# A two-layer decoder trunk: another order of attention scores in the mixers, and no zero matmuls there

**Profile.** The page is one execution under the profiler, slowest core; times in us unless marked ns, Lnnn a source line. Parts: engine busy times, 40 slices in busy tenths (PEclk is TensorE's granted clock), DMA queues, the critical chain, the costliest instruction groups (busy, mean ns, idle before and its releaser), DMA issues.

```text
span 1454.2 us, 19188 instructions
## 1 busy us (share of the span) xinstructions
PE 1429.9 (98%) x6856; PEld 1185.8 (82%) x6856; DVE 1141.7 (79%) x941; ACT 945.4 (65%) x834; POOL 57.6 (4%) x81
## 2 busy tenths in 40 slices
PE   7999999999999999999999999999999999999998
PEld 5878888888878888888888888888888888888886
DVE  4576555556576788898888888889888898888887
ACT  5365343435554677777777777777777777777774
POOL 3021000000010000000000000000000000000000
PEclk9999999999999999999999999999999999999999
DMA  9728665655514599999999999999999999999994
GB/s 365 223 66 261 203 199 177 199 177 170 190 59 139 193 379 366 361 396 373 338 378 380 372 365 395 371 316 401 372 376 385 369 384 325 389 375 359 412 391 153
DMA packets 194939, 440.06 MB, mean 303 GB/s; under 512 B 7241, under 2 KB 9537, under 8 KB 194769
## 3 DMA queue, kind: packets, MB, share of 16 engines
q1 hardware_dynamic: 191088, 426.41, 80.3%
q0 software_dynamic: 3808, 13.08, 3.9%
HBM read 433.17 MB, written 6.29 MB: 302 GB/s over the span
## 4 chain that ended last, share of the span: by engine, by line
PE 97%; DVE 2%; issue 1%; DMA 0%; SPq 0%; ACT 0%; DVEq 0%
PE bank L392 30%; PE bank L394 29%; PE bank L393 29%; PE bank L1587 2%; PE bank L1536 1%; DVE wlo L359 1%; PE bank L1332 1%; PE bank L1361 1%; PE bank L1708 1%; PE bank L1709 1%; PE bank L1452 0%; PE bank L1463 0%; PE bank L1672 0%; PE bank L1399 0%; PE bank L1324 0%
## 5 line engine op out<-in xcount | busy, mean ns | idle before, releaser
L359 DVE TENSOR_TENSOR wlo<-raw,whi 128x2048 fp32r<-128x2048 f32 (+1 forms) x404 | 922.0, 2286 | 212.2 <-ACT whi L354 211.8
L354 ACT ACTIVATE whi<-raw 128x2048 fp32r<-128x2048 f32 (+1 forms) x404 | 773.4, 1915 | 396.9 <-PE bank L394 386.1
L392 PE MATMUL bank<-whi,xTh 128*128 128x512 f32 (+1 forms) x1360 | 535.0, 393 | 4.8 <-issue 3.4
L394 PE MATMUL bank<-whi,xTl 128*128 128x512 f32 (+1 forms) x1360 | 527.7, 388 | 0.0
L393 PE MATMUL bank<-wlo,xTh 128*128 128x512 f32 (+1 forms) x1360 | 526.9, 387 | 0.0
L392 PEld LDWEIGHTS bank<-whi,xTh 128*128 128x128 f32 x1360 | 256.2, 188 | 58.0 <-issue 4.1
L394 PEld LDWEIGHTS bank<-whi,xTl 128*128 128x128 f32 x1360 | 255.9, 188 | 53.6
L393 PEld LDWEIGHTS bank<-wlo,xTh 128*128 128x128 f32 x1360 | 256.5, 189 | 50.0
L392 PE MATMUL bank<-whi,gTh 128*128 128x512 f32 x544 | 212.6, 391 | 0.0
L394 PE MATMUL bank<-whi,gTl 128*128 128x512 f32 x544 | 211.8, 389 | 0.0
L393 PE MATMUL bank<-wlo,gTh 128*128 128x512 f32 x544 | 211.7, 389 | 0.0
(11 more groups left out here) (233 smaller groups left out, 547.5 us busy)
## 6 DMA issues: line engine op xcount, KB each, us to landing
raw<-in_expert_w SPq DMA_DIRECT2D x336, 1024.0 KB, 7.1
raw<-in_ffn_w SPq DMA_DIRECT2D x42, 1024.0 KB, 5.0
raw<-in_w_in SPq DMA_DIRECT2D x16, 1024.0 KB, 5.2
raw<-in_w_out SPq DMA_DIRECT2D x8, 1024.0 KB, 8.6
big<-in_cmp_w POOLq DMA_DIRECT2D x4, 1024.0 KB, 8.9
ct<-in_consts SPq DMA_DIRECT2D x1, 1381.0 KB, 14.7
raw<-in_w_in SPq DMA_DIRECT2D x2, 560.0 KB, 17.8
x<-in_x SPq DMA_DIRECT2D x1, 1024.0 KB, 4.9
```

The source lines that it names most:

```text
L354: nc.scalar.activation(u.hi[:, 0:n], u.raw[:, 0:n], ACT.Copy).then_inc(s_hi, 1)
L359: nc.vector.tensor_tensor(u.lo[:, 0:n], u.raw[:, 0:n], u.hi[:, 0:n].bitcast(F32), ALU.subtract).then_inc(s_lo, 1)
L392: nc.tensor.matmul(o, xh, wh, start=start, stop=False)
L394: return nc.tensor.matmul(o, xl, wh, start=False, stop=stop)
```

**Starting point.**

- median of three runs: 1456.37 us
- the profiled execution: 1455.99 us, span 1454.2 us
- PE busy: 1429.9 us (98%)
- DVE, ACT, POOL busy: 1141.7 us (79%), 945.4 us (65%), 57.6 us (4%)
- share of PE in the chain that ended last: 97%
- zero matmuls (L1361), both mixers and the router: 47, median 397 ns
- mean granted TensorE clock: 0.996

**Computes.**

```python
def hybrid_mixer(hn, ...):
    proj = hn @ w_in                                   # 1024 x 2188
    ya = nsa_mixer(q, k_cmp, v_cmp, k_sel, v_sel, k_win, v_win, gates, ...)
    yb = sgu_mixer(u, v, ...); yc = pool_mixer(pin, ...); yd = shortconv_mixer(bg, cg, hin, ...)
    y = rms_norm(stack([ya, yb, yc, yd]), out_g)       # each 256 wide
    return y @ w_out                                   # 1024 x 1024
def nsa_mixer(...):                                    # 4 heads of 64
    p_c = softmax(mask(q @ kc)) * valid_c; o_c = p_c @ vc     # 15 compressed keys
    o_s = softmax(mask(q @ k_sel)) @ v_sel             # all 4 blocks of 64 are within the top 16
    o_w = softmax(mask(q @ k_win)) @ v_win             # causal; the window of 512 covers all
    return gates[0] * o_c + gates[1] * o_s + gates[2] * o_w
for layer in range(2):
    x = x + hybrid_mixer(rms_norm(x), ...)
    x = x + (swiglu if layer == 0 else moe_swiglu)(rms_norm(x), ...)   # d_ff 3584; top 2 of 8 experts
```

**Change tried.** On DVE, the scores of round 1 go ahead of the compressed scores, those of round 2 behind them, and those of round 3 into round 1's wait; the rest of W_out's second unit goes from round 0 to behind round 3. On ACT, the exponentials of rounds 1 and 2 go ahead of the compressed exponentials and of the copy of the turned compressed probabilities. On PE, the scores of round 3 go between the products of rounds 0 and 1, the compressed transposes behind the product of round 1, and the transposes of round 2 ahead of the compressed product. The 17 zero matmuls of each mixer are gone; the 13 at the router stay.

```diff
 ACT, mixer
+                probs(1)
                 act.wait_ge(cs_in, L + 1)
                 nc.scalar.activation(scc[:], scc[:], ACT.Exp).then_inc(cs_exp, 1)
-                probs(1)
                 copy_probs(1)
+                probs(2)
                 act.wait_ge(cT_psum, L + 1)
                 nc.scalar.copy(pcT[:].rearrange("p t q -> p (t q)"), bank[0][:, 0:NT * P]).then_inc(cT_ready, 1)
                 k = 3 * L + 1
-                probs(2)
                 copy_probs(2)
 DVE, mixer
+                scores(1)
                 dve.wait_ge(cs_psum, L + 1)
...
                 tt(scc[:], scc[:], bc(mxc[:], 3, CP), ALU.subtract).then_inc(cs_in, 1)
-                scores(1)
+                scores(2)
                 dve.wait_ge(cs_exp, L + 1)
...
                     link(tt(cf[:, i, :], cf[:, i, :], gates[:, t, :, 1 + br], ALU.mult))
-                    if i + 2 < 4:
-                        scores(i + 2)
                     if meanwhile is not None:
                         meanwhile()
...
-                attend(0, lambda: rest_unit(dve, wout[1]))
-                attend(1, normalise_others)
+                attend(0)
+
+                def third_scores():
+                    scores(3)
+                    normalise_others()
+
+                attend(1, third_scores)
                 compressed_out()
                 attend(2)
                 split_lo(k, k, Y_ORDER[0:6])
                 attend(3)
+                rest_unit(dve, wout[1])
 PE, mixer
                     i.then_inc(cT_psum, 1)
-                    scores(3)
...
                 pe.wait_ge(zero_ready, 1)
-                keep_warm(3, 7)
                 pe.wait_ge(vbd_ready, L + 1)
                 turn_probs(0)
-                keep_warm(2, 7)
...
-                    if i:
+                    if i % 2:
                         turn_probs(i)
                     meanwhile()
...
-                attend(0, lambda: keep_warm(2, 7))
-                keep_warm(3, 7)
+                attend(0, lambda: None)
+                scores(3)
                 pe.wait_ge(mix_done, 6 * (L + 1))
-                attend(1, turn_compressed)
-                pe.wait_ge(zero_ready, 1)
+                attend(1, lambda: None)
+                turn_compressed()
+                turn_probs(2)
                 compressed_out()
-                attend(2, lambda: keep_warm(3, 0))
-                keep_warm(4, 0)
+                attend(2, lambda: None)
                 attend(3, turn_others)
```

**After the run.** The kernel needs nearly the same time, 0.23% less.

The kernel takes 1452.68 us, the median of nine runs (1450.44 to 1454.52), where the kernel before took 1456.37 us in the same sets (1455.62 to 1457.36). The ratio is 0.9977, with an interval of 0.9969 to 0.9986: 0.23% faster, which is 3.3 us (the two medians differ by 3.7 us). The prediction was 1455.2 us.

What follows compares the result with a forecast made beforehand. No engine is full in the attention; a DVE-ACT-PE chain sets when W_out starts, and PE bounds everything behind. Sum: 1456.4 - 1.8 (sooner W_out) + 0.6 (clock) = 1455.2 us, range 1452.6 to 1458.2.

Steps and rivals of the forecast that it cites:

- PE bounds what follows: Behind the attention of both mixers everything is bound by PE, so a sooner start of W_out comes through whole.
- The step that failed: Attention of both mixers: at an unchanged clock W_out starts about 0.9 us sooner in each, 1.8 us in all, mostly by order.
- two parts: Round 1's transposes come near 87.6 instead of 88.04; round 3's scores no longer stand between them and the product behind.
- the zero matmuls stood in nearly nobody's way: The 34 zero matmuls stand in front of waits in the two mixers' attention; removing them all frees 0.1 us a mixer.
- the clock would take something back: TensorE's clock in the mixers' attention: longer idle without zero matmuls brings one or two falls, about 1.3 us each; 0.6 lost.
- The way to slower: PE so thin that the clock stays low through both attentions into W_out: two to three falls a mixer, 1460.0 us; slower 0.11.

**Why the prediction was right in its direction and too small.**

The forecast was 1455.2 us, 1.2 us less, most likely within 0.2% of before. Measured were 1452.68 us and a ratio of 0.9977 (0.9969 to 0.9986): 3.3 us less, just past 0.2%, which the forecast had given a chance of 0.15, and at the lower edge of the range that was given. That it still lies in the range is in part luck: in the traced pair the last stores ended 0.7 us later behind the last operation, which the forecast had no term for; without that the pair would be 4.0 us apart, and the changed kernel's run, at 1452.0 us, below the range.

- **The main cause is the new order of the attention.** From the transposes of round 0 to the first product of W_out the old order took 21.41 us at a granted clock of 1.00, the new one 19.29 us: 2.12 us in each of two mixers. PE bounds what follows, as the forecast said, so this came through whole: in the traced pair W_out of mixer 1 started 3.99 us sooner, and so did the last operation of the kernel. With the new order and 8 zero matmuls a mixer in PE's idle time, both mixers stayed at 1.00, took 19.3 us, and the kernel ran at 0.9961 of before.
- **The step that failed is the size of that term.** The forecast gave the order 0.9 us a mixer, in two parts, and both were near: the transposes of round 1 were to come 0.4 us sooner after those of round 0 and came 0.67 us sooner; the scores of round 3 no longer stand between these transposes and the product behind them, which was the remaining half microsecond and gave 0.52. But it let the gain end at the product of round 1. From there to W_out the old order took 10.08 us and the new one 9.15, 0.93 us less, and the forecast put nothing on that. It had no price for the 2.28 us of DVE that form the rest of W_out's second unit and that moved out of round 0. With 8 zero matmuls a mixer in, putting this rest back cost 1.24 us a mixer, all of it behind the product of round 1 (10.40 us to W_out), as PE then waited 0.54 us for DVE's compressed sum and 0.5 us longer for the exponentials of round 3.
- **The sooner scores of round 1 carry the front.** Put back behind the compressed block, at a clock of 1.00, they cost 1.71 us a mixer, all of it ahead of the transposes of round 1. That is more than the 0.67 us that the order gained there, because the scores of round 3 (1.06 us) still stood ahead of these transposes.
- **That the zero matmuls stood in nearly nobody's way was right.** The forecast gave them 0.1 us a mixer (and left this out of its sum). Without them, and with the old order kept, the kernel became slower, 1.0011 (1.0002 to 1.0020); the transposes of round 1 came 8.99 us after those of round 0, and 9.00 with them. Only behind the product of round 1 they cost 0.09 us (5.96 against 5.87 us to the transposes of round 3).
- **That the clock would take something back was right; how much is less sure.** The forecast had one or two falls of 1.3 us each, where before has one, and a loss of 0.6 us. The traced run has one, in the other mixer, of 20.82 - 19.29 = 1.53 us where before's cost 1.27: 0.26 us lost. Over all runs the changed kernel ran at 0.9977 of before and the one with 8 zero matmuls a mixer at 0.9961, 0.16% or 2.3 us apart; their intervals (0.9969 to 0.9986, 0.9948 to 0.9975) overlap a little. So the order is a gain of about 4.2 us; what the clock and the end of the run made of it differs from run to run.
- **The way to slower did not come about with this order.** It was that PE would be so thin that the clock stays low through both attentions. It did with the scores of round 1 put back and no zero matmuls: the idle time ahead of the scores of round 3 was 2.74 us, ten microseconds of mixer 1 had a clock of 0.65, and the kernel took 1.0035 of before.
- **What stays open.** Of each kernel one run was traced, so how often either mixer falls is not known. With the rest put back and no zero matmuls the time scattered from 1454.41 to 1458.91 us at clocks of 0.994 to 0.987; only a short run of these was traced, so where the long ones lost the clock is not known. That moving the rest alone, in the old order, would give the whole 0.93 us was not run.

**What to carry to other kernels.**

When a change reorders engines, price every piece of work that it moves, also the one that seems a filler: 2.28 us of weight rounding in an engine with slack cost 1.24 us a mixer, since a later step of the chain stood behind it in the same queue. And take the two effects apart by experiment: hold the clock with matmuls of zeros where the engine idles, and compare orders at the same clock, part by part of the chain. Without that, putting the scores of round 1 back showed 8.4 us where the order accounts for 3.4.

**What the runs showed that was not expected.**

- The same idle time lets the clock fall in one mixer and not in the other. In the changed kernel PE idles 2.05 us ahead of the first product in both; mixer 0 went on at 1.00, mixer 1 fell to 0.50, and its next sixteen instructions took 3.78 us instead of 2.23. In the kernel before, it was the other way round after 2.09 us. The Trainium skill ("TensorE: Matmul & The Clock Gate", Part 1: The HAM clock gate) says that the gate watches activity on a free-running schedule, which makes the same kernel vary from run to run; nine runs of the changed kernel agree with that, with 1450.44 to 1454.52 us and mean clocks of 0.993 to 0.996, but no run here shows that this decides between the two mixers.
- A longer wait came with longer falls. Putting the scores of round 1 back cost 1.71 us a mixer at 1.00, 3.4 us in all; without zero matmuls it cost 1.0035 - 0.9977, or 0.58%, 8.4 us.
- Five zero matmuls (1.45 us) in the idle time of 2.05 us, and three in an earlier one of 0.92 us, went with a clock of 1.00 in both mixers of the traced run, without moving the next product; with five in a longer wait (1.40 us of them, 1.59 us still idle) the clock stayed at 1.00 too. In the traces of the three kernels with 8 zero matmuls all six mixers stayed at 1.00; in those of the four kernels with none it was one mixer of eight, and with the 17 of the kernel before one of two.
- The router, which the change leaves alone, scatters as well: from 460 to 490 us the mean clock was 0.89 in the traces of the kernel before and of the changed one, and 0.77 with 8 zero matmuls a mixer. Where single runs differ by some 2 us, the cause may lie there.
